# A three-slot ring for the high parts from XO00 on, V01 by units, and two transposes moved inside products

## The edit

- `ring_place`: from the 20th split unit on (number 19, the first unit of XO00) the high parts use three ring slots, and ScalarE's split waits for the unit three before. The fourth slot becomes a home from the use of split unit 15; a split unit whose home it is gets its low part written in place there.
- V01 is multiplied unit by unit (first unit for both groups of memory rows, then the second) instead of group by group.
- ScalarE's splits of XO00's second unit and of XO01's units stand behind the softmax's exponentials, or between the copies of the attended rows; VectorE sums `m_full` before, not after, it writes the low parts of the attended rows, and `MEMORY_SLOT` is in the plan from V01's second unit on.
- Second layer: `carried_turn(3)` is issued in the middle of `memory_scores(0)` instead of behind it, and `fold_turn(5, 1)` in the middle of FI1_0's first unit instead of behind it.

```diff
@@ -55,6 +55,7 @@
 N = 512
 UNIT_KT = 4
 RING = 4
+NARROW = 19
 RAW = 10
 GEMM_BANKS = 4
 PIECE_ENDS = (1, 2, 4, 6, 8)
@@ -139,8 +140,8 @@
     for u in range(2):
         for n in range(2):
             run(f"XQ0{n}", 0, (u,))
-    for i in range(2):
-        for u in range(2):
+    for u in range(2):
+        for i in range(2):
             run("V01", i, (u,))
     run("XO00")
     run("XO01", 0, (0,))
@@ -231,6 +232,13 @@
 SPLIT_UNITS = [u for u in range(FIRST_DIRECT) if SOURCES[u][0] not in WHOLE]
 SPLIT_NUMBER = {u: n for n, u in enumerate(SPLIT_UNITS)}
 LANDINGS = 12
+
+
+def ring_place(n):
+
+    return n % RING if n < NARROW else (n - NARROW) % (RING - 1)
+
+
 HIGH_SLOTS = range(RAW, RAW + RING)
 KEY_SLOT, VALUE_SLOT, ROWS_SLOTS, XT_SLOTS, MEMORY_SLOT, ATTENDED_SLOTS = 14, 15, (16, 17), (18, 19), 20, (21, 22)
 
@@ -244,7 +252,9 @@
 def plan_slots():
 
     free = [(-2 * RAW, slot, None, len(UNITS)) for slot in range(RAW)]
-    free += [(u, RAW + SPLIT_NUMBER[u] % RING, ("used", u), len(UNITS)) for u in SPLIT_UNITS[-RING:]]
+    free += [(u, RAW + ring_place(SPLIT_NUMBER[u]), ("used", u), len(UNITS)) for u in SPLIT_UNITS[1 - RING:]]
+    spare = SPLIT_UNITS[NARROW - RING]
+    free += [(spare + 0.5, RAW + RING - 1, ("used", spare), len(UNITS))]
     free += [(CHUNKS["iv"].units[1] + 0.6, slot, ("xt", None), len(UNITS)) for slot in XT_SLOTS]
     free += [(CHUNKS["K00"].units[0] - 0.5, KEY_SLOT, ("state", None), KEY_END)]
     free += [(CHUNKS["K00"].units[0] - 0.4, VALUE_SLOT, ("state", None), VALUE_END)]
@@ -252,12 +262,12 @@
              for slot, event in zip(ROWS_SLOTS, ("recurrence", "outputs"))]
     free += [(CHUNKS["V01"].units[n] - 0.3 + 0.6 * n, slot, (event, None), ATTENDED_ENDS[n])
              for n, (slot, event) in enumerate(zip(ATTENDED_SLOTS, ("scores", "attended")))]
-    free += [(CHUNKS["XO00"].units[1] + 0.3, MEMORY_SLOT, ("memory", None), len(UNITS))]
+    free += [(CHUNKS["V01"].units[1] + 0.2, MEMORY_SLOT, ("memory", None), len(UNITS))]
     homes = []
     for u in range(len(UNITS)):
         at = min(n for n in range(len(free)) if free[n][3] > u and free[n][0] == min(f[0] for f in free if f[3] > u))
         _, slot, event, until = free.pop(at)
-        assert u >= FIRST_DIRECT or slot not in HIGH_SLOTS
+        assert u >= FIRST_DIRECT or slot not in HIGH_SLOTS[:-1]
         homes.append((slot, event))
         free.append((u, slot, ("used", u), until))
     return homes
@@ -358,6 +368,8 @@
         def low(u):
 
             slot = HOMES[u][0]
+            if slot == RAW + RING - 1:
+                return w_hi[:, RING - 1]
             return w_low[:, slot] if slot < RAW else w_extra_low[slot - KEY_SLOT]
 
         logf, key, val = carve(0, GROUPS, N), carve(2048, GROUPS, N), carve(4096, OWN, N)
@@ -453,10 +465,10 @@
                 if u not in SPLIT_NUMBER:
                     continue
                 n = SPLIT_NUMBER[u]
-                kt, pair = UNITS[u][0], n % RING
+                kt, pair = UNITS[u][0], ring_place(n)
                 wait_landed(act, u)
                 if n >= RING:
-                    used_free(act, SPLIT_UNITS[n - RING])
+                    used_free(act, SPLIT_UNITS[n - RING if n < NARROW else n - RING + 1])
                 nc.scalar.activation(w_hi[:, pair, 0:kt], home(u)[:, 0:kt], ACT.Copy).then_inc(w_hi_ready, 1)
 
         def split_lo(dve, units):
@@ -624,7 +636,7 @@
                         split_free(pe, u)
                     if ready is not None:
                         ready(k)
-                    slot = SPLIT_NUMBER[u] % RING
+                    slot = ring_place(SPLIT_NUMBER[u])
                     first, last = OPENS[at] and step == 0, CLOSES[at] and step == len(tiles) - 1
                     if ch.feature_major:
                         c = slice(i * P, i * P + P)
@@ -961,8 +973,8 @@
                                                   x_qt[:, (2 * h + d) * P:(2 * h + d + 1) * P],
                                                   mem_k0[:, 2 * h + d], start=d == 0, stop=d == 1)
                     mm.then_inc(s("xs_ps"), 1)
+                gemm("V01", 1, mem_group(1), units=(0,))
                 gemm("V01", 0, mem_group(0), units=(1,))
-                gemm("V01", 1, mem_group(1), units=(0,))
                 for m in range(MT):
                     for h in range(X_HEADS):
                         pe.wait_ge(s("xs_prob"), h + 1)
@@ -1025,8 +1037,11 @@
                 def memory_scores(half):
                     pe.wait_ge(s("memory_taken"), 4 + 2 * half + 2)
                     for k in range(KT):
-                        if half and k == KT // 2:
-                            prob_turn(0)
+                        if k == KT // 2:
+                            if half:
+                                prob_turn(0)
+                            else:
+                                carried_turn(3)
                         for b in range(2):
                             mm = nc.tensor.matmul(aux_ps[2 + half][CHUNK * b:CHUNK * b + CHUNK, 0:256],
                                                   queries_t[:, half, k, CHUNK * b:CHUNK * b + CHUNK],
@@ -1074,7 +1089,6 @@
                 through_keys(1, 1)
                 carried_turn(2)
                 memory_scores(0)
-                carried_turn(3)
                 memory_scores(1)
                 mixed_memory(0, 0)
                 prob_turn(1)
@@ -1139,8 +1153,7 @@
                         pe.wait_ge(s("h_ready"), FI + n - 1)
                     transpose(aux_ps[n % 2][:, 0:P], act1[:, n % 2]).then_inc(s("h_ps"), 1)
 
-                direct("FI1_0", 0, own_rows, halves("a_ready", 8), units=(0,))
-                fold_turn(5, 1)
+                direct("FI1_0", 0, own_rows, halves("a_ready", 8), units=(0,), inside=lambda: fold_turn(5, 1), before=2)
                 direct("FI1_0", 0, own_rows, halves("a_ready", 8), units=(1,))
                 fold_squares(5)
                 for n in range(1, FI):
@@ -1634,16 +1647,17 @@
             query(1)
             query_turned_0(0)
             query_turned_0(1)
-            hi_through("XO00")
+            hi_through("XO00", 0)
             softmax_exp_0()
+            hi_through("XO00", 1)
             mem_value(1, 0)
             for m in range(MT):
                 prob_turned(m)
-            hi_through("XO01", 0)
             mem_value(1, 1)
             attended_hi(0)
+            hi_through("XO01", 0)
+            attended_hi(1)
             hi_through("XO01", 1)
-            attended_hi(1)
             hi_through("FI0_0", 0)
             norm_hi(2, 0)
             hi_through("FI0_1", 0)
@@ -2103,12 +2117,12 @@
             softmax_max_0()
             softmax_prob_0()
             lo_through("XO00", 1)
-            lo_through("XO01", 0)
+            dve.wait_ge(product_done, CHUNKS["V01"].products[1] + 1)
+            tt(m_full[:, :, :], m_hi[:, :, :].bitcast(F32), m_lo[:, :, :].bitcast(F32),
+               ALU.add).then_inc(s("m_whole"), 1)
             attended_lo(0)
             attended_lo(1)
-            tt(m_full[:, :, :], m_hi[:, :, :].bitcast(F32), m_lo[:, :, :].bitcast(F32),
-               ALU.add).then_inc(s("m_whole"), 1)
-            lo_through("XO01", 1)
+            lo_through("XO01")
             residual("XO0", 0)
             lo_through("FI0_0", 0)
             norm_lo(2, 0)
```

## What the kernel has to compute

```python
# DEPTH = 2, D_MODEL = 1024, SEQ = 512, float32 throughout
memn = rmsnorm(mem, norm_mem)
for l in range(DEPTH):
    h = rmsnorm(x, norm_mix[l])
    if l % 2 == 0:   # HGRN2 recurrence and Conformer convolution, one input and one output product
        z = h @ even_w_in[e]
        q, fz, iv, g, ga, gg = jnp.split(z, EVEN_SPLITS, axis=-1)
        o_a = hgrn2_mixer(q, fz, iv, g, lb_all[e], hgrn_out_norm[e])
        o_b = conformer_conv(ga, gg, conv_w[e], conv_b[e], conv_ln_g[e], conv_ln_b[e])
        mix = jnp.concatenate([o_a, o_b], axis=-1) @ even_w_out[e]
    else:            # sliding-window attention with sinks
        mix = swa_sink_attention(h, swa_w_qkv[o], swa_b_qkv[o], swa_sinks[o], swa_w_o[o], swa_b_o[o])
    x = x + mix
    # q = h @ w_q; k, v = memn @ w_kv; softmax over 256 memory rows, 4 heads of 256; o @ w_o
    x = x + memory_cross_attention(rmsnorm(x, norm_xattn[l]), memn, xattn_w_q[l], xattn_w_kv[l], xattn_w_o[l])
    # (silu(gate) * up) @ w_out, hidden width 2816
    x = x + swiglu_ffn(rmsnorm(x, norm_ffn[l]), ffn_w_in[l], ffn_w_out[l])
return rmsnorm(x, norm_final)
```

## Baseline

| | before |
|---|---|
| time, median of 3 | 454.77 us (454.55 to 454.84) |
| profiled execution: time / span of the slowest core | 452.98 us / 451.4 us |
| spans of the 8 cores | 449.5 to 451.4 us |
| PE (TensorE matmul) busy | 438.0 us (97%) |
| PEld (TensorE weight load) busy | 332.3 us (74%) |
| DVE (VectorE) busy | 256.2 us (57%) |
| ACT (ScalarE) busy | 220.4 us (49%) |
| transfers | 136.75 MB, mean 303 GB/s |
| chain that ended last | PE 75%, DMA 9%, DVE 7%, issue 4%, ACT 3% |

### One profiled run, no edit

How to read it: one execution, slowest core, us unless ns; L and a number is a source line. 1 busy time by engine, 2 the same in 40 slices (tenths; PEclk the granted TensorE clock), 3 DMA queues, 4 the chain that set the end, 5 groups by cost and what they waited for, 6 DMA issues and landing times.

```text
span 451.4 us, 7871 instructions; the slowest of 8 cores (449.5 to 451.4 us)
## 1 busy us (share of the span) xinstructions
PE 438.0 (97%) x2727; PEld 332.3 (74%) x2727; DVE 256.2 (57%) x390; ACT 220.4 (49%) x330; POOL 29.2 (6%) x30
## 2 busy tenths in 40 slices
PE   8999999999999999999999999999999899999994
PEld 8889988679985588887888888845564675666662
DVE  3856799999986566688999979422320101100001
ACT  4884886732436366669877768224413211211100
POOL 0010204213100000000000000010100000000000
PEclk9999999999999999999999999999999999999999
DMA  6899998897479997899989999999999989999980
GB/s 182 238 335 347 332 346 274 246 343 240 171 203 314 352 343 271 290 304 334 347 285 324 327 338 334 340 343 346 346 349 320 341 300 324 330 351 341 345 296 24
DMA packets 21366, 136.75 MB, mean 303 GB/s; under 512 B 2376, under 2 KB 3144, under 8 KB 5840
## 3 DMA queue, kind: packets, MB, share of 16 engines
q1 hardware_dynamic: 21184, 136.12, 90.5%
q10 hardware_dynamic: 144, 0.13, 0.1%
HBM read 135.97 MB, written 0.26 MB: 302 GB/s over the span
## 4 chain that ended last, share of the span: by engine, by line
PE 75%; DMA 9%; DVE 7%; issue 4%; ACT 3%; POOLq 0%; DVEq 0%; SPq 0%; POOL 0%; ACTq 0%
PE gemm_ps L658 21%; PE gemm_ps L637 9%; PE gemm_ps L639 9%; PE gemm_ps L638 9%; DMA w_raw<-in_stream 7%; PE gemm_ps L662 5%; PE aux_ps L590 4%; DMA w_extra<-in_stream 2%; DVE conv_y L1777 2%; PE gemm_ps L632 2%; PE gemm_ps L633 2%; PE aux_ps L753 2%; PE gemm_ps L634 2%; PE aux_ps L1031 2%; PE gemm_ps L689 2%
## 5 line engine op out<-in xcount | busy, mean ns | idle before, releaser
L469 DVE TENSOR_TENSOR w_low<-w_raw,w_hi 128x2048 fp32r<-128x2048 f32 (+2 forms) x39 | 82.6, 2124 | 14.7 <-ACT w_hi L460 14.6
L460 ACT ACTIVATE w_hi<-w_raw 128x2048 fp32r<-128x2048 f32 (+2 forms) x39 | 69.0, 1781 | 14.5 <-DMA w_raw<-in_stream 10.1
L637 PE MATMUL gemm_ps<-w_hi,a_hi 128*128 128x512 f32 x120 | 48.8, 407 | 0.9 <-DVE w_extra_low L469 0.7
L639 PE MATMUL gemm_ps<-w_hi,a_lo 128*128 128x512 f32 x120 | 47.0, 392 | 0.0
L658 PE MATMUL gemm_ps<-w_raw,a_full 128*64 128x256 f32 x368 | 43.8, 384 | 0.0
L469 DVE TENSOR_TENSOR w_extra_low<-w_extra,w_hi 128x2048 fp32r<-128x2048 f32 (+1 forms) x18 | 39.0, 2169 | 4.6 <-ACT w_hi L460 4.6
L1777 DVE SCALAR_TENSOR_TENSOR conv_y<-arena,vec,conv_y 128x128 f32<-128x128 f32 x120 | 37.4, 388 | 0.1
L658 PEld LDWEIGHTS gemm_ps<-w_raw,a_full 128*64 128x64 f32 x368 | 25.0, 137 | 14.1 <-issue 2.5
L460 ACT ACTIVATE w_hi<-w_extra 128x2048 fp32r<-128x2048 f32 (+1 forms) x18 | 32.7, 1820 | 3.3 <-PE gemm_ps L639 3.3
L2139 POOL TENSOR_TENSOR stat<-stat,minus_half 128x1 f32<-128x1 f32 (+2 forms) x11 | 11.2, 1016 | 352.2 <-DVE stat L1921 161.3
L637 PEld LDWEIGHTS gemm_ps<-w_hi,a_hi 128*128 128x128 f32 x120 | 22.5, 188 | 6.7 <-issue 2.4
(11 more groups left out here) (267 smaller groups left out, 830.5 us busy)
## 6 DMA issues: line engine op xcount, KB each, us to landing
w_raw<-in_stream SPq DMA_DIRECT2D x73, 1024.0 KB, 12.7
w_extra<-in_stream SPq DMA_DIRECT2D x35, 1024.0 KB, 11.0
w_late<-in_stream SPq DMA_DIRECT2D x12, 1024.0 KB, 21.4
w_raw<-in_stream SPq DMA_DIRECT2D x4, 512.0 KB, 12.2
xt_raw<-in_x_feat SPq DMA_DIRECT2D x3, 512.0 KB, 9.6
w_extra<-in_stream SPq DMA_DIRECT2D x3, 512.0 KB, 6.7
mem_tok<-in_mem SPq DMA_DIRECT2D x1, 1024.0 KB, 27.0
xt_raw<-in_x_feat SPq DMA_DIRECT2D x2, 256.0 KB, 3.9
```

What stands on the lines that cost most here:

```text
L460: nc.scalar.activation(w_hi[:, pair, 0:kt], home(u)[:, 0:kt], ACT.Copy).then_inc(w_hi_ready, 1)
L469: nc.vector.tensor_tensor(low(u)[:, 0:kt], home(u)[:, 0:kt], w_hi[:, pair, 0:kt].bitcast(F32), ALU.subtract).then_inc(w_lo_ready, 1)
L637: nc.tensor.matmul(o, hi(k), w_hi[:, slot, n], start=first, stop=False)
L639: mm = nc.tensor.matmul(o, lo(k), w_hi[:, slot, n], start=False, stop=last)
```

## Forecast, written ahead of the run

TensorE was taken to bound the kernel nearly everywhere, with no wait of its own on transfers. Closing two waits gains 1.1 + 0.7 = 1.8 us, ring and extra home add nothing: 453.0 us, range 452.2 to 454.4.

## Measured

Change in run time: -0.42%.

The changed kernel takes 453.19 us (median of 20 executions) against 454.9 us (median of 20) for the kernel before. The ratio is 0.9958, 95% interval 0.9949 to 0.9968, which is 1.9 us less (1.5 to 2.3). A ratio is taken from undisturbed executions alone, so it and a pair of medians can differ by 0.1%.

What follows compares the result with a forecast made beforehand.

Steps and rivals of the forecast that it cites:

- The sum is 1.1 + 0.7 = 1.8 us, all of it on the path.: Second layer's memory scores (1.1 us) and FI1_0's second unit (0.7 us): turnings inside products close both PE waits, 1.8 us.
- The narrower ring: FI0: split and low part take 4.2 us plus hand-overs, needed after 5.5 to 5.8 us; about 1 us of slack.
- V01 by units and the moved splits: V01 is the same work in another order; XO01's moved splits land about 1 us before their use.
- The extra home ... gains nothing itself; but the end of the stream ... has the room for PE to be 1.8 us earlier.: Weight stream: transfers only run further ahead; they end about 439 us, PE's products near 445, so PE can be 1.8 us earlier.
- I expect no stall of PE here.: FI0 with three ring slots: ScalarE's later split and VectorE keep pace, so PE does not stall.

## Review

### Why the prediction was right in its time and wrong in two of its reasons

**The main cause.** The kernel can't end before TensorE (PE) has done its work, nor before the stream of weights has brought its last units and PE has used them; before the change the two end almost together. The change makes PE's last part 1.8 us shorter by two transposes moved inside products, and the stream gets further ahead because a ring slot freed early lets it run one unit (1 MB) further. The whole gain needs both. With the two transposes alone the kernel took 0.9994 of the time before (0.9979 to 1.0008): PE waited 0.5 to 2.7 us for the last weights on every core instead. With everything but the two transposes it took 0.9981 (0.9968 to 0.9994), about 0.9 us less. With the whole change but the extra slot for transfers it took 0.9992 (0.9976 to 1.0008). With all of it, 0.9958 (0.9949 to 0.9968). That it is the stream and not the slot as such was shown from the other side: the two transposes alone with 1 MB less to transfer measured 0.9961 (0.9944 to 0.9979).

**What held.**
- "The sum is 1.1 + 0.7 = 1.8 us, all of it on the path." The two waits of PE, 1.1 us on the copy of a query tile and 0.7 us on `a_full`, are gone in full. From the first memory score to the last folding product PE takes 95.9 us on the five cores that wait for no landing, after 97.8.
- The narrower ring makes no gap of PE in the first layer's FFN input products (FI0): split and low part end in time, though ScalarE and VectorE come later. Nor do V01 by units and the moved splits: from the memory scores of the first cross-attention to the end of FI0 PE keeps the pace of the kernel before to 0.1 us.
- Time and range: 453.0 us forecast, 453.19 measured, 452.2 to 454.4 given. That the time came out so near is luck: two errors, described next, cancel.

**What failed.**
- "The extra home ... gains nothing itself; but the end of the stream ... has the room for PE to be 1.8 us earlier." (The extra home is the ring slot that is given to the transfers early.) This step failed. It rested on one profile without a single wait on a transfer, with transfers that seemed to end 5 us before PE. That profile was of an execution of 452.98 us, while the median was 454.8: it was shorter by as much as the effect. The distance from the end of all transfers to PE's end isn't the room either: each of the last units has its own, and a 1 MB unit takes about 3 us at the 335 to 345 GB/s of the last stages, while PE uses one up in 1.73 us. The last full unit landed 1.8 to 2.9 us before PE started on it in that profile. In a second profile of the same kernel (456.37 us) four of eight cores waited 1.0 to 1.5 us for the last weights, and the other four had only 0.2 to 0.8 us of room, which is less than the 1.8 us that the transposes ask for.
- "I expect no stall of PE here." True for FI0, of which it was said, but the sum put the ring's cost at nothing for the whole kernel, and at FO01 (the second output chunk of the FFN) it isn't. With three slots the split of a unit starts two units before its use. Where both are full that is 5.5 us; where one is FO00's half unit it is 2.73 + 1.37 = 4.1 us, and from the start of the split (274.99) to the first product (279.45) it takes 4.46 us. The wait is recorded as 0.43 us, delays PE by 0.68 us, and is the whole of the 0.7 us that the middle of the kernel (from the first layer's attended rows to the second layer's first folding product) is longer on every core (120.0 after 119.3). With the half unit moved elsewhere the wait moved with it; with the low part in another slot it stayed.

**The sum as the runs have it.** Two transposes -1.8 us; narrow ring +0.7 us; waits on the last landings that an ordinary execution had before and the changed one hardly has, about -0.8 us as the mean of the cores (98.6 less 97.8 us, from one profile of a long execution, so an estimate). That is -1.9 us, and -1.5 to -2.3 was measured. The last term is the weak one. By the same sum everything but the transposes would gain 0.1 us, and it measured 0.9 (0.3 to 1.5). The time is that of the slowest core, on which these waits came to 1.6 us in that profile; 1.0 to 1.2 us would fit both measurements, again as an estimate. The forecast had -1.8, 0 and 0: it left out a cost of 0.7 us and a gain of about 1 us. How much of the stream's lead comes from V01 by units and the earlier sum wasn't tried on its own; without the extra slot they brought no gain.

DMA share and rate show the stream's bound directly: from 387 to 430 us the kernel before moves 343 GB/s at a share of 1.00, the changed one 338 at 1.00. The Trainium skill ("HBM Reference", section Specifications (TRN2)) gives about 358 GB/s for each core when both of a pair stream; the trace agrees to within 6%.

### What to carry to other kernels

- Where PE is busy 97% of the span and the transfers' share is 1.00 in a late stage (here from 387 to 430 us), two bounds lie side by side. Shortening one alone can measure as nothing; cut a little of the other's work in a trial kernel to see which one holds.
- Compare the profiled execution's own time with the median before you conclude from a wait that isn't there. Here it was 1.8 us off, as much as the change was worth; look at all cores too, and at how long before its use each of the last transfers lands.
- When a ring gets narrower, check its lead at the shortest units, not at the common ones.

### What the runs showed of the hardware

The same program differs from one execution to the next by 0.3 to 5 us on a core (the two profiles of the kernel before), nearly all of it in two places, the first 95 us and the last landings. Between them the middle is 119.2 or 119.3 us on all sixteen cores of the two profiles, and the other stages repeat to 0.4 us. So a stage like the middle, measured between two matmuls, resolves 0.1 us where whole times resolve 0.5.

A short wait in a stream of matmuls costs more than its recorded length. The products of FO01 start 0.23 us apart, while each is recorded as 0.39 us long, so that they overlap. The wait recorded as 0.43 us in front of FO01 delayed PE by 0.68 us, and with the half unit moved, two waits recorded as 0.30 and 0.24 us delayed it by 0.58 and 0.49 us.
